# Keys and values of the first attention from unsplit float32 operands, in a one-core two-block transformer kernel

## Chip, cores and metric

The kernel runs on one core of one Trainium2 chip. The metric is the device time of one execution in microseconds (us), as the median of several runs. TensorE is called PE here, its weight loads PEld, VectorE DVE, ScalarE ACT, GpSimd POOL, and SyncE, which issues most DMAs, SP.

## What is computed

Two transformer blocks over 256 tokens of width 1024, all in float32. The first has two layers: a latent attention with 16 heads (its inputs come from two low-rank latents, 768 wide for the queries, 256 wide for keys and values) and a block attention. The second block has gated linear attention and grouped attention side by side, and then a mixture of 64 experts, of which each token uses two. The change is in the latent attention:

```python
h = x @ w_in
c_q, c_kv, k_rope, gate = jnp.split(h, [Q_LORA, Q_LORA + KV_LORA, Q_LORA + KV_LORA + ROPE_A], axis=-1)
q = (rms_norm(c_q, q_norm) @ w_uq).reshape(B, S, H_A, NOPE_A + ROPE_A)
kv = (rms_norm(c_kv, kv_norm) @ w_ukv).reshape(B, S, H_A, NOPE_A + V_A)
k_nope, v = kv[..., :NOPE_A], kv[..., NOPE_A:]
```

`rms_norm(c_kv) @ w_ukv` is a product of 256 x 256 by 256 x 2048.

## The kernel before

**Projections.** All dense projections but the last (`w_out_2`) use split operands: a float32 value is written as a high part in the reduced format fp32r plus a low part, also in fp32r, and one product becomes three matmuls (high x high, high x low, low x high). Weights are split in two pieces for each block: ACT casts the high part (`split_hi`, L832), DVE subtracts it from the whole to give the low part (`split_lo`, L1215), in place in the ring slot. Activations are split as they leave PSUM after being transposed. For the latents this is `latents_to_hi` on ACT (L883 to L886) and `latents_to_lo` on DVE (L1312). `w_out_2` is the exception: `project` (L1929) multiplies float32 by float32 in one instruction for each chunk of 128 rows, with tiles of 128x128 stationary and 128x512 moving.

**Jobs.** A job is one block of columns for one tile of 128 tokens; it fills one of two PSUM banks, which ACT or DVE must have emptied from the job before last (`proj_in_sbuf`). Around the change the order is written out by hand on each engine. PE does eight query jobs (`mla_w_uq`), then eight key-value jobs (`mla_w_ukv`, `project_keys`, L1954 to L1966, matmuls at L1964); after each job it transposes the heads of the job two before (`query_heads`, `key_heads`, four transposes, L1905). Then comes the first attention (L1990 scores, L1992 causal mask, L1905 transposes, L2020 values), which starts when all transposed keys are in SBUF (`xt_ready`).

**Beside it.** ACT empties each key-value job with two copies (L914, L916) and, after jobs 0, 2 and 4, casts a piece of the output weights `mla_w_o`. DVE copies each transposed group of keys out of PSUM (`heads_out`, L1174), and after groups 1 to 6 it computes half a piece of the low part of `mla_w_o` (L1215, 128x1024). The split of the `mla_w_ukv` weights stands earlier in both programs: two ACT casts and two DVE subtractions beside query jobs 4 and 5.

**Loads.** SP loads weight blocks into four ring slots; a block is issued when the last job of the block four before is done on PE (L575). Later it loads the experts, each when PE has used what stood in the slot (L584 gate and up, L588 down).

Of the kernel before, what the change touches and what calls it, by code (L numbers as in the profile page):

```python
# [22 lines left out]
F32R = mybir.dt.float32r  # L23
# [3 lines left out]
P = 128  # L27
D = 1024
SEQ = 256
# [6 lines left out]
Q_LORA, KV_LORA = 768, 256  # L36
# [23 lines left out]
FRONT = 4  # L60
FRONT_SLOT = (4, 0, 2, 3)
SLOT = 4096
# [32 lines left out]
def block_of(job):  # L95
    name, b, _ = job
    first = min(i for i, x in enumerate(BLOCKS) if x[0] == name)
    return first if name == "mla_w_ukv" else first + b
# [4 lines left out]

SPLIT = [n for n, block in enumerate(BLOCKS) if block[0] != "w_out_2"]


HI_AREA = dict(zip(SPLIT, ("ring5", "ring1", "heads", "ring5", "ring1",
                           "query", "ring5", "ring1", "rest", "latents",  # L110
                           "ring5", "ring1",
                           "heads", "values", "ring5", "ring1",
                           "heads", "ring5", "ring1", "ring5",
# [75 lines left out]
def build(nc, t):  # L189

    where, const_cols = const_layout()
    with ExitStack() as ctx:
# [36 lines left out]
        def within_spare(name, shape, at, dt=F32):  # L229
            return nc.alloc_sbuf_tensor_at(name, shape, dt, offset=spare_at + 4 * at)  # L230
# [22 lines left out]
        query_hi = [shared(f"query_hi{n}", [P, 1152], qk_at + 4 * 1152 * n) for n in range(2)]  # L253
        latent_hi = shared("latent_hi", [P, Q_LORA // P, SEQ], val_at)
        latent_lo = shared("latent_lo", [P, Q_LORA // P, SEQ], qk_at + 4 * 4096)
        key_latent_hi = within_spare("key_latent_hi", [P, KV_LORA // P, SEQ], SLOT + 2752, F32R)
        key_latent_lo = within_spare("key_latent_lo", [P, KV_LORA // P, SEQ], SLOT + 3264, F32R)
        heads_hi = [shared(f"heads_hi{n}", [P, SLOT // 2], qk_at + 4 * (4096 * n + 2048)) for n in range(2)]
        values_hi = [shared(f"values_hi{n}", [P, SLOT // 2], at) for n, at in enumerate((qk_at, val_at))]
        stage_hi = [shared(f"stage_hi{n}", [P, SLOT // 2], at) for n, at in enumerate((qk_at + 4 * 6144, stage_at))]  # L260
# [229 lines left out]
        def slot_of(b):  # L490
            return FRONT_SLOT[b % FRONT]
# [276 lines left out]
        def _(act):  # L768
# [54 lines left out]
            def split_hi(b, piece, chunks=range(4)):  # L823

                k, w, _, hi = piece_of(b, piece)
                if piece == 0 and chunks[0] == 0:
                    act.wait_ge(block_landed[b % FRONT], 16 * (b // FRONT + 1))
                    earlier = [x for x in SPLIT if x < b and HI_AREA[x] == HI_AREA[b]]
                    if earlier:
                        act.wait_ge(proj_in_psum, LAST_JOB[earlier[-1]] + 1)  # L830
                if BLOCKS[b][0] != "w_in_2":
                    last = nc.scalar.copy(hi, w)  # L832
                else:
                    n = BLOCKS[b][3]
                    for c in chunks:
                        gain = gain_cols[:, GAIN_N1 + 4 * piece + c:GAIN_N1 + 4 * piece + c + 1]
                        last = nc.scalar.mul(hi[:, n * c:n * c + n], w[:, n * c:n * c + n], gain)
                if chunks[-1] == 3:
                    last.then_inc(hi_ready, 1)
# [35 lines left out]
            def latents_to_hi(tile):  # L875

                for half in range(2):
                    n = TR["latents"] + 2 * tile + half
                    act.wait_ge(tr_in_psum, n + 1)
                    src = tr_bank[n % 2][:].rearrange("p (c s) -> p c s", s=P)  # L880
                    at = slice(tile * P, tile * P + P)
                    if half == 0:
                        last = nc.scalar.copy(latent_hi[:, 0:4, at], src)  # L883
                    else:
                        nc.scalar.copy(latent_hi[:, 4:6, at], src[:, 0:2, :])
                        last = nc.scalar.copy(key_latent_hi[:, :, at], src[:, 2:4, :])  # L886
                    last.then_inc(x_hi_drained, 1)

            for (_, _, tile), src in drained([("mla_w_in", 3, tile) for tile in range(TILES)], 1):
# [7 lines left out]
            for n, job in enumerate([("mla_w_uq", b, tile) for b in range(4) for tile in range(TILES)]):  # L897
                if n in (0, 2):
                    split_whole(block_of(("mla_w_uq", 2 + n // 2, 0)))
                if n in (4, 5):  # L900
                    split_hi(block_of(("mla_w_ukv", 0, 0)), n - 4)
                if n == 6:
                    split_hi(block_of(("mla_w_o", 0, 0)), 0)
                if n >= 4:
                    act.wait_ge(tr_in_psum, TR["q_a"] + n - 3)
                src = start_job(job)
                nc.scalar.mul(stage[:, n % 4, :].rearrange("p (h d) -> p h d", h=4)[:, :, 0:QKD],
                              src[:, 0:4 * QKD].rearrange("p (h d) -> p h d", h=4), SCALE_A).then_inc(proj_in_sbuf, 1)
# [235 lines left out]
        def _(dve):  # L1144
# [60 lines left out]
            def split_lo(b, pieces=(0, 1), chunks=range(4)):  # L1205

                for piece in pieces:
                    k, w, lo, hi = piece_of(b, piece)
                    dve.wait_ge(hi_ready, k + 1)
                    n = BLOCKS[b][3]  # L1210
                    if BLOCKS[b][0] != "w_in_2":
                        if len(chunks) < 4:
                            at = slice(n * chunks[0], n * (chunks[-1] + 1))
                            w, lo, hi = w[:, at], lo[:, at], hi[:, at]
                        last = nc.vector.tensor_tensor(lo, w, hi.bitcast(F32), ALU.subtract)  # L1215
                    else:
                        for c in chunks:
                            gain = gain_cols[:, GAIN_N1 + 4 * piece + c:GAIN_N1 + 4 * piece + c + 1]
                            at = slice(n * c, n * c + n)
                            last = nc.vector.scalar_tensor_tensor(lo[:, at], w[:, at], gain, hi[:, at].bitcast(F32),  # L1220
                                                                  ALU.mult, ALU.subtract)
                    if chunks[-1] == 3:
                        last.then_inc(split_ready, 1)
# [77 lines left out]
            def latents_to_lo(tile):  # L1301

                for half in range(2):
                    n = tr[0]
                    dve.wait_ge(x_hi_drained, 4 + 2 * tile + half + 1)
                    src = tr_bank[n % 2][:].rearrange("p (c s) -> p c s", s=P)
                    at = slice(tile * P, tile * P + P)
                    parts = ([(latent_lo[:, 0:4, at], src, latent_hi[:, 0:4, at])] if half == 0 else
                             [(latent_lo[:, 4:6, at], src[:, 0:2, :], latent_hi[:, 4:6, at]),
                              (key_latent_lo[:, :, at], src[:, 2:4, :], key_latent_hi[:, :, at])])  # L1310
                    for lo, whole, hi in parts:
                        last = nc.vector.tensor_tensor(lo, whole, hi.bitcast(F32), ALU.subtract)  # L1312
                    last.then_inc(tr_in_sbuf, 1)
                    tr[0] += 1
# [45 lines left out]
            for n in range(8 + LAG):  # L1360
                if n < 8:
                    q_a_rope(n)
                if n >= LAG:
                    heads_out(q_a, n - LAG, 4, P)
                if n - LAG >= 4:
                    i = n - LAG - 4
                    nc.vector.tensor_copy(
                        stage[:, i, :].rearrange("p (h d) -> p h d", h=4)[:, :, NOPE:QKD],
                        key_rope[:, i % 2:i % 2 + 1, :].to_broadcast([P, 4, ROPE])).then_inc(key_rope_placed, 1)
                if n in (0, 2):  # L1370
                    split_lo(block_of(("mla_w_uq", 2 + n // 2, 0)))
                if n in (4, 5):
                    split_lo(block_of(("mla_w_ukv", 0, 0)), (n - 4,))
                if n == 6:
                    split_lo(block_of(("mla_w_o", 0, 0)), (0,))

# [518 lines left out]
        def _(pe):  # L1895
# [58 lines left out]
            def project_keys(part, tile):  # L1954

                n = JOB["mla_w_ukv", part, tile]
                k, _, lo, hi = piece_of(block_of(("mla_w_ukv", 0, 0)), part // 2)
                pe.wait_ge(split_ready, k + 1)
                pe.wait_ge(proj_in_sbuf, n - 1)
                columns = slice(512 * (part % 2), 512 * (part % 2) + 512)  # L1960
                for c in range(2):
                    at = (slice(None), c, slice(tile * P, tile * P + P))
                    for x, w in ((key_latent_hi, hi), (key_latent_hi, lo), (key_latent_lo, hi)):
                        last = nc.tensor.matmul(proj_bank[n % 2][:], x[at], w[:, c, columns],  # L1964
                                                start=(c == 0 and w is hi and x is key_latent_hi),
                                                stop=(c == 1 and x is key_latent_lo))  # L1966
                last.then_inc(proj_in_psum, 1)

            def project_whole(job):
# [618 lines left out]
```

## Time and profile before

| what | value |
|---|---|
| runs | 1369.59, 1371.21, 1372.81 us; median 1371.21 |
| the profiled execution | 1371.29 us, of which the span of instructions is 1369.5 us |
| PE busy | 1033.0 us, 75% |
| DVE busy | 455.4 us, 33% |
| ACT busy | 298.4 us, 22% |
| DMA | 464.35 MB, mean 339 GB/s |
| chain that ended last | DMA 50%, PE 40%, DVE 6%, ACT 1% |

The time falls in two parts: about 475 us of attention and projections, with PE busy nearly all the time, and about 895 us of experts, bound by the loading of their weights. Matmuls are pipelined in the profile: a matmul's duration is longer than the distance to the next one, and what a run of them costs is read from the distance of the starts or from the chain.

### The profile page before, as it was taken

The page shows a single profiled execution, that of the slowest core. Times are in us where ns is not written, and L with a number is a line of the kernel's source. Part 1 is how long each engine was busy: PE and PEld are TensorE (multiplying, and loading weights), DVE is VectorE, ACT ScalarE, POOL GpSimd, SP SyncE. Part 2 cuts the span into 40 slices and gives each one's busy share as a digit, 9 for nine tenths or more (in the row PEclk, how much of TensorE's full clock was granted, in tenths as well). Part 3 has the DMA queues.
Part 4 walks back from the last instruction along what each step waited for, and adds up shares of the span by engine and source line. Part 5 has one row for each costly group of instructions (what it writes and reads, how often), then busy time and mean ns, then how long its engine had stood idle before and what let it go on. Part 6 is the DMA issues. An engine that isn't in the chain of part 4 may idle for free.

```text
span 1369.5 us, 21789 instructions
## 1 busy us (share of the span) xinstructions
PE 1033.0 (75%) x9296; PEld 666.8 (49%) x9296; DVE 455.4 (33%) x1009; ACT 298.4 (22%) x627; POOL 36.1 (3%) x34
## 2 busy tenths in 40 slices
PE   8999999999999978475665657567566766647565
PEld 6997788878775544242332323234232333324232
DVE  4786785787953422011111101111110111111112
ACT  5654352644731211000100101101000110100000
POOL 0000101011101000000000000000000000000000
PEclk9999999999999999887988979888887988988898
DMA  9562354415575899999999999999999999999996
GB/s 328 155 232 70 133 169 161 156 32 180 181 311 200 332 430 426 423 428 428 423 428 427 425 427 427 425 427 426 426 426 426 426 425 427 427 424 427 427 424 266
DMA packets 71237, 464.35 MB, mean 339 GB/s; under 512 B 6874, under 2 KB 15892, under 8 KB 38548
## 3 DMA queue, kind: packets, MB, share of 16 engines
q1 hardware_dynamic: 69312, 458.90, 82.0%
q10 hardware_dynamic: 1876, 4.75, 1.0%
q8 instruction: 35, 0.57, 0.2%
q14 instruction: 14, 0.11, 0.0%
HBM read 462.59 MB, written 1.05 MB: 339 GB/s over the span
## 4 chain that ended last, share of the span: by engine, by line
DMA 50%; PE 40%; DVE 6%; ACT 1%; SPq 1%; issue 1%; POOL 0%; DVEq 0%; ACTq 0%
DMA ring<-in_w_up 48%; PE bank L1948 15%; PE bank L2425 13%; PE bank L1905 3%; PE bank L1929 2%; DMA ring<-in_w_down 2%; PE bank L1990 2%; PE bank L2020 2%; DVE ring_lo L1215 1%; SPq L584 1%; PE bank L2054 1%; PE bank L2445 1%; DVE qk L1174 1%; DMA res<-in_x 1%; DVE ring_lo L1220 1%
## 5 line engine op out<-in xcount | busy, mean ns | idle before, releaser
L2425 PE MATMUL bank<-ring,expert_area 128*32 128x256 f32 x3840 | 309.9, 489 | 219.1 <-DMA ring<-in_w_up 219.1
L2425 PEld LDWEIGHTS bank<-ring,expert_area 128*32 128x32 f32 x3840 | 143.5, 135 | 378.1 <-DMA ring<-in_w_up 239.0
L1948 PE MATMUL bank<-ring_lo,xt_hi 128*128 128x512 f32 (+3 forms) x576 | 182.9, 386 | 0.6 <-DVE small L1446 0.4
L1792 DVE TENSOR_TENSOR expert_area<-expert_area,bank 128x128 f32<-128x128 f32 x64 | 18.3, 286 | 459.7 <-ACT expert_area L1105 459.7
L1105 ACT ACTIVATE expert_area<-bank 128x128 f32<-128x128 f32 x64 | 17.8, 278 | 609.2 <-PE bank L2425 609.2
L2445 PE MATMUL bank<-ring,consts 128*32 128x256 f32 x1952 | 118.2, 382 | 27.1 <-DVE consts L1794 26.9
L1948 PEld LDWEIGHTS bank<-ring_lo,xt_hi 128*128 128x128 f32 x576 | 104.2, 188 | 20.3 <-issue 3.3
L2445 PEld LDWEIGHTS bank<-ring,consts 128*32 128x32 f32 x1952 | 60.0, 109 | 67.5 <-DVE consts L1794 20.1
L1948 PE MATMUL bank<-ring_lo,xt_lo 128*128 128x512 f32 (+2 forms) x240 | 91.2, 380 | 0.0
L1798 DVE COPY consts<-bank 32x256 f32<-32x256 f32 x63 | 26.5, 421 | 130.8 <-PE bank L2445 130.8
L2514 PE MATMUL bank<-consts,expert_area 128*128 128x512 f32 x120 | 55.1, 602 | 16.2 <-DVE consts L1799 16.2
L1109 ACT COPY consts<-bank 32x256 f32<-32x256 f32 x63 | 22.8, 361 | 203.7 <-PE bank L2445 203.7
L1215 DVE TENSOR_TENSOR ring_lo<-ring,ring_lo 128x2048 fp32r<-128x2048 f32 (+3 forms) x32 | 55.8, 1765 | 15.8 <-ACT ring_lo L832 15.6
L2407 PEld LDWEIGHTS bank<-consts,wide 128*128 128x128 f32 x480 | 56.0, 192 | 7.2 <-issue 7.2
L2407 PE MATMUL bank<-consts,wide 128*128 128x128 f32 x480 | 56.0, 275 | 0.0
L2437 PE MATMUL bank<-consts,expert_area 128*128 128x128 f32 x64 | 21.0, 329 | 46.0 <-DVE expert_area L1792 46.0
L1782 DVE TENSOR_TENSOR expert_area<-bank,pick_gain 128x512 f32<-128x512 f32 x32 | 22.2, 692 | 94.0 <-PE bank L2407 92.5
L1948 PEld LDWEIGHTS bank<-ring_lo,xt_lo 128*128 128x128 f32 x240 | 45.1, 188 | 8.4
L759 POOL TENSOR_TENSOR rstd<-var,power 128x1 f32<-128x1 f32 (+3 forms) x15 | 17.3, 1159 | 1091.4 <-DVE var L1881 909.6
L832 ACT CAST ring_lo<-ring 128x2048 fp32r<-128x2048 f32 (+2 forms) x28 | 45.2, 1657 | 0.2 <-DMA ring<-in_mla_w_o 0.2
L2437 PEld LDWEIGHTS bank<-consts,expert_area 128*128 128x128 f32 x64 | 8.9, 139 | 74.1 <-DVE expert_area L1792 74.1
L1990 PE MATMUL bank<-qk 128*128 128x256 f32 (+2 forms) x160 | 42.0, 384 | 3.5 <-DVE qk L1174 2.7
(319 smaller groups left out, 1257.2 us busy)
## 6 DMA issues: line engine op xcount, KB each, us to landing
ring<-in_w_down SPq DMA_DIRECT2D x60, 2048.0 KB, 25.0
ring<-in_w_gate SPq DMA_DIRECT2D x59, 2048.0 KB, 18.5
ring<-in_w_up SPq DMA_DIRECT2D x58, 2048.0 KB, 23.1
ring<-in_moba_w_kv SPq DMA_DIRECT2D x4, 2048.0 KB, 8.4
ring<-in_moba_w_in SPq DMA_DIRECT2D x4, 2048.0 KB, 8.2
ring<-in_w_in SPq DMA_DIRECT2D x3, 2048.0 KB, 8.3
ring<-in_mla_w_uq SPq DMA_DIRECT2D x4, 1152.0 KB, 5.9
ring<-in_mla_w_o SPq DMA_DIRECT2D x2, 2048.0 KB, 7.9
```

Of the source, the lines that this page charges most:

```text
L832: last = nc.scalar.copy(hi, w)
L1215: last = nc.vector.tensor_tensor(lo, w, hi.bitcast(F32), ALU.subtract)
L1905: last = nc.tensor.transpose(tr_bank[n % 2][0:cols, P * i:P * i + rows], x, ident[0:rows, 0:rows])
L1929: last = nc.tensor.matmul(proj_bank[n % 2][:, 0:width], xt[:, c, tile * P:tile * P + P], w[:, c, :], start=(c == 0), stop=(c == kc - 1))
L1948: last = nc.tensor.matmul(dst, x[at], w[:, c, :], start=(piece == 0 and c == 0 and w is hi and x is x_hi), stop=(piece == 1 and c == per - ...
L1990: last = nc.tensor.matmul(dst[:, 0:keys], lhs, rhs, start=True, stop=not causal)
L2020: last = nc.tensor.matmul(out_bank[m // 8 % 2][:, HD * (h % 8):HD * (h % 8) + HD], probs_t[:, m % 2, P * k:P * k + P], values(h, k), start ...
L2407: last = nc.tensor.matmul(bank[c // 4][:, P * (c % 4):P * (c % 4) + P], routed[:, tile, c, :], onehot[:, tile, :], start=(tile == 0), stop ...
L2425: last = nc.tensor.matmul(hidden_in[SLOTS * j:SLOTS * j + SLOTS, :], picked[:, c, SLOTS * i:SLOTS * i + SLOTS], both[:, :, c, j // 2, j % ...
L2437: nc.tensor.transpose(hidden_t_in, hidden, ident).then_inc(hidden_t_in_psum, 1)
L2445: last = nc.tensor.matmul(down_in[SLOTS * j:SLOTS * j + SLOTS, :], hidden_t[:, SLOTS * k:SLOTS * k + SLOTS], w[k][:, 256 * j:256 * j + 256 ...
L2514: nc.tensor.matmul(final_sum[tile][half][:], back[:, P * tile:P * tile + P], expert_out[:, 512 * half:512 * half + 512], start=False, stop ...
```

## The change

`mla_w_ukv` is no longer among the split blocks, so its two ACT casts and two DVE subtractions go, and so do the high and low tiles of the key-value latents: ACT's copy at L886 now writes the whole float32 value to one tile, and DVE's subtraction for the low part (one of the forms of L1312) is dropped. Each key-value job then has two float32 matmuls in place of six fp32r ones, reading the weights as they landed in the ring; it waits for the landing of the block instead of its split.

```diff
-SPLIT = [n for n, block in enumerate(BLOCKS) if block[0] != "w_out_2"]
+SPLIT = [n for n, block in enumerate(BLOCKS) if block[0] not in ("mla_w_ukv", "w_out_2")]
...
-        key_latent_hi = within_spare("key_latent_hi", [P, KV_LORA // P, SEQ], SLOT + 2752, F32R)
-        key_latent_lo = within_spare("key_latent_lo", [P, KV_LORA // P, SEQ], SLOT + 3264, F32R)
+        key_latent = within_spare("key_latent", [P, KV_LORA // P, SEQ], SLOT + 2752)
...
-                        last = nc.scalar.copy(key_latent_hi[:, :, at], src[:, 2:4, :])
+                        last = nc.scalar.copy(key_latent[:, :, at], src[:, 2:4, :])
...
-                if n in (4, 5):
-                    split_hi(block_of(("mla_w_ukv", 0, 0)), n - 4)
...
-                             [(latent_lo[:, 4:6, at], src[:, 0:2, :], latent_hi[:, 4:6, at]),
-                              (key_latent_lo[:, :, at], src[:, 2:4, :], key_latent_hi[:, :, at])])
+                             [(latent_lo[:, 4:6, at], src[:, 0:2, :], latent_hi[:, 4:6, at])])
...
-                if n in (4, 5):
-                    split_lo(block_of(("mla_w_ukv", 0, 0)), (n - 4,))
...
                 n = JOB["mla_w_ukv", part, tile]
-                k, _, lo, hi = piece_of(block_of(("mla_w_ukv", 0, 0)), part // 2)
-                pe.wait_ge(split_ready, k + 1)
+                b = block_of(("mla_w_ukv", 0, 0))
+                w = ring[:, slot_of(b), :].rearrange("p (c n) -> p c n", c=2)
+                pe.wait_ge(block_landed[b % FRONT], 16 * (b // FRONT + 1))
                 pe.wait_ge(proj_in_sbuf, n - 1)
-                columns = slice(512 * (part % 2), 512 * (part % 2) + 512)
                 for c in range(2):
-                    at = (slice(None), c, slice(tile * P, tile * P + P))
-                    for x, w in ((key_latent_hi, hi), (key_latent_hi, lo), (key_latent_lo, hi)):
-                        last = nc.tensor.matmul(proj_bank[n % 2][:], x[at], w[:, c, columns],
-                                                start=(c == 0 and w is hi and x is key_latent_hi),
-                                                stop=(c == 1 and x is key_latent_lo))
+                    last = nc.tensor.matmul(proj_bank[n % 2][:], key_latent[:, c, tile * P:tile * P + P],
+                                            w[:, c, 512 * part:512 * part + 512], start=(c == 0), stop=(c == 1))
                 last.then_inc(proj_in_psum, 1)
```

## Rows read from the trace of the kernel before

**Rows 1.** The page, the span in 40 slices: PE busy and granted clock.
```profile
PE   8999999999999978475665657567566766647565
PEclk9999999999999999887988979888887988988898
```

**Rows 2.** Windows: stretch, length, busy of PE, PEld, DVE, ACT, POOL, clock, DMA.
```profile
58.00:87.00 29.00, 29.00 (x177) 28.74 (x176) 24.43 (x52) 16.04 (x18) 0.00 (x0) 1.00 0.75 259
...
87.00:101.50 14.50, 14.50 (x82) 12.06 (x81) 11.90 (x20) 10.03 (x20) 0.00 (x0) 1.00 0.43 146
101.50:105.80 4.30, 1.11 (x10) 0.67 (x8) 4.22 (x6) 1.61 (x3) 0.00 (x0) 0.90 0.75 253
105.80:111.90 6.10, 6.10 (x32) 5.66 (x32) 2.56 (x10) 2.75 (x12) 0.00 (x0) 0.51 0.79 214
111.90:149.00 37.10, 36.75 (x263) 32.28 (x263) 24.07 (x70) 17.95 (x55) 3.83 (x3) 1.00 0.08 30
...
475.00:1369.00 894.00, 576.46 (x6686) 299.78 (x6674) 133.31 (x366) 81.69 (x205) 1.04 (x2) 0.86 1.00 420
```

**Rows 3.** SP's waits: who waited for whom, us in total, times, longest.
```profile
SPq L584 <- PE bank L2425: 592.5, 57, 11.9
```

**Rows 4.** The chain, 86 to 107 us: start, duration, what.
```profile
86.90 1.39 PE bank L1964 x6
88.29 0.44 PE bank L1905 x4
88.72 1.41 PE bank L1964 x6
...
94.95 1.13 DVE ring_lo L1215
...
105.12 0.61 DVE qk L1174
```

**Rows 5.** The timeline of PE, 64 to 107 us: start, duration, instruction, [idle before].
```profile
86.30 0.60 PE L1905 MATMUL bank<-consts,stage 128*128 128x128 f32 x4
...
100.93 1.03 PE L1905 MATMUL bank<-consts,stage 128*128 128x128 f32 x8
102.40 0.63 PE L1905 MATMUL bank<-consts,stage 128*128 128x128 f32 x4 [0.44 <-DVE qk L1174]
105.78 0.79 PE L1990 MATMUL bank<-qk 128*128 128x128 f32 x2 [2.75 <-DVE qk L1174]
```

**Rows 6.** The timeline of DVE, 64 to 107 us.
```profile
94.26 0.69 DVE L1174 COPY qk<-bank 128x512 f32<-128x512 f32 x1 [1.13 <-PE bank L1905]
...
101.56 0.69 DVE L1174 COPY qk<-bank 128x512 f32<-128x512 f32 x1
```

**Rows 7.** The chain, 360 to 560 us: float32 matmuls of L1929, two records each.
```profile
435.80 3.44 PE bank L1929 x8
...
440.97 6.92 PE bank L1929 x16
```

**Rows 8.** The timeline of PE, 416 to 450 us: the first L1929 jobs.
```profile
418.33 7.13 PE L1929 MATMUL bank<-ring,xt 128*128 128x512 f32 x16
```

**Rows 9.** By tile latents_hi and key_latent_hi: the splits, ns min/median/max, first and last start.
```profile
L832 ACT CAST latents_hi<-ring x2: 1894/1898/1903, 74.1 to 76.3; 128x2048 fp32r<-128x2048 f32 x2
L1215 DVE TENSOR_TENSOR ring_lo<-ring,latents_hi x2: 2281/2282/2284, 78.0 to 81.7; 128x2048 fp32r<-128x2048 f32 x2
L1312 DVE TENSOR_TENSOR key_latent_lo<-bank,key_latent_hi x2: 414/415/416, 52.4 to 56.6; 128x256 fp32r<-128x256 f32 x2
```

**Rows 10.** The timeline of PE, 105.7 to 116 us: scores of four steps of the attention.
```profile
109.68 0.74 PE L1990 MATMUL bank<-qk 128*128 128x128 f32 x2
...
110.85 0.74 PE L1990 MATMUL bank<-qk 128*128 128x128 f32 x2
...
112.55 0.44 PE L1990 MATMUL bank<-qk 128*128 128x128 f32 x2
...
113.24 0.44 PE L1990 MATMUL bank<-qk 128*128 128x128 f32 x2
```

More of the change, by code:

```diff
@@ L102 @@
 LAST_JOB = [max(n for n, job in enumerate(JOBS) if block_of(job) == b) for b in range(len(BLOCKS))]
-SPLIT = [n for n, block in enumerate(BLOCKS) if block[0] != "w_out_2"]
+SPLIT = [n for n, block in enumerate(BLOCKS) if block[0] not in ("mla_w_ukv", "w_out_2")]
 HI_AREA = dict(zip(SPLIT, ("ring5", "ring1", "heads", "ring5", "ring1",
-                           "query", "ring5", "ring1", "rest", "latents",
+                           "query", "ring5", "ring1", "rest",
                            "ring5", "ring1",
```

## Prediction, made before the changed kernel was built

> **What bounds the kernel now.** I began with the page's slices [rows 1]: PE's busy share is 8 or 9 tenths for the first fourteen slices, so the place of the change (about 50 to 106 us, slices 2 to 4) lies where PE is nearly always at work. Then came the windows [rows 2]. Between 58 and 87 us, in the query jobs, PE is busy 29.00 of 29.00 us; between 87 and 101.5 us, in the key-value jobs, 14.50 of 14.50. From 101.5 to 105.8 us PE has 1.11 us of work and DVE 4.22: the attention waits for the last keys. From 105.8 to 111.9 us PE is full but at a granted clock of 0.51, which is the 1.2 GHz level; afterwards it is 1.00 (2.4 GHz) again. The experts, from 475 us on, are bound by loads: DMA share 1.00, PE busy 576.46 of 894 us. SP issues those loads as PE gives slots free [rows 3], so a shift of the whole front part moves the stream of loads, and the end, by as much. A microsecond lost on the path before 475 us is a microsecond lost.
>
> The chain [rows 4] names PE for the first four key-value jobs, with 1.39 to 1.41 us for six matmuls and 0.44 for four transposes, and DVE from 94.26 us on, with 1.13 us for half a piece of `mla_w_o` between copies. One could read from it that DVE bounds the later half. The timelines show more. DVE had waited 1.13 us for PE at 94.26 [rows 6], and it needs 0.69 + 1.13 = 1.82 us per group, while PE needs 1.39 + 0.44 = 1.83. At 101.56 DVE starts its copy of group 5 [rows 6]; PE began those transposes at 100.93 [rows 5], and a group of four lasts 0.60. PE and DVE are tied within 0.05 us, and whichever becomes slower sets the pace.
>
> **The change, part by part.**
>
> *Matmuls.* Removed: six fp32r matmuls per job, 1.40 us in the chain. Added: two float32 matmuls with the same tiles as L1929, 128x128 stationary and 128x512 moving. There, eight records take 3.44 us and sixteen take 6.92 [rows 7]. A float32 matmul leaves two records, so it costs 0.86 us, and a job 1.72. The highest reading is the first jobs' 7.13 us for sixteen [rows 8], which gives 1.78 per job. PE's time per job grows by 1.72 - 1.40 = 0.32 us (up to 0.38), and for eight jobs by 2.6 us (up to 3.0). In place: PE's eight jobs with their transposes run from 86.30 to 100.93 [rows 5], 14.63 us. With 1.72 + 0.43 for each they need 17.2 us, also 2.6 more. The transposes of group 5 would begin at about 103.5.
>
> A rule of the Trainium skill (FP8 and Floating Point Precision, TensorE Precision Notes) prices this otherwise: a true FP32 product takes four passes through the array. Two of them are then eight passes against the six of before, and if every pass cost what an fp32r one does in the chain (1.40 / 6 = 0.233 us), the job would take 1.87 us and the sum 3.7 us. The trace disagrees in size, since 0.86 is 3.7 of those passes. The sum goes by the rows.
>
> *Who is late next.* PE's period becomes 2.15 us and DVE's stays 1.82, so DVE waits some 0.3 us in every group and PE alone sets the pace. From group 5 on, DVE has its copies and two more halves of `mla_w_o` between them, in program order. Before, this tail took from 101.56 to 105.78, 4.22 us, with PE's last transposes inside it, held 0.44 us for a DVE copy, and then 2.75 us of idle PE [rows 5]. Nothing in the tail changes, so it moves as a whole: the attention begins at about 108.4 instead of 105.78. The last ACT copies precede the last transposes as before, shifted too.
>
> *Splits.* Removed on ACT: two casts of 1.90 us, 3.8 us. Removed on DVE: two subtractions of 2.28 us and two of 0.415, 5.4 us [rows 9]. I take the gain on the path as nothing. They lie at 74 to 84 and 52 to 57 us; PE has no idle time between 58 and 101.5 [rows 2], and the tie with DVE after 94 us starts from a DVE that had already caught up and waited [rows 6]. What covers them is PE's own work. If that cover were missing, 5.4 us would be the most that could come back. The copy at L886 stays, with another output type; I take no change.
>
> *Waits.* The wait for the split becomes a wait for the landing of the weights. ACT cast them from 74.1 us on [rows 9], so they had landed 12 us before PE's first use at 86.7. Nothing queues behind it. No DMA is added or removed. SP's next load into that ring slot waits for the last key-value job and goes 2.6 us later, as its users do.
>
> **Sum.** Matmuls +2.6, splits 0, tail 0, waits 0. The profiled execution took 1371.29 us (span 1369.5 and 1.8 around it), so it would be 1373.9; it stands 0.1 above the median of the three runs, 1371.21, and from that the forecast is **1373.8 us**, 0.19% more. What a measurement of this kernel can tell from no change is about 0.2%, 2.7 us. This forecast lies just inside that.
>
> **Rivals.**
>
> *The low clock moves less than the work (+1.5 to 0).* In the one execution seen, the attention's first 6.1 us run at half clock after the pause. A step there takes 110.85 - 109.68 = 1.17 us against 0.69 at full clock (112.55 to 113.24) [rows 10]; over 6.1 us that is about 2.5 us lost. The pause will be as long as before but 2.6 us later. If the clock comes back near the same moment, 111.9, only 3.5 of the 6.1 us are slow and 1.1 us comes back: +1.5, 1372.7. If it doesn't fall at all, 2.5 come back: 1371.3. For it: the fall is a threshold effect of a pause of only 2.75 us. Against: the pause and the work around it are the same, and before's three runs already spread over 3.2 us. The Trainium skill (TensorE: Matmul & The Clock Gate, Part 1) says that the gate's window runs free and isn't reset by the kernel's start; by that rule the moment differs from run to run in both kernels, and on average nothing comes back. No run here shows that yet.
>
> *Float32 costs more here than in L1929: the other side, slower beyond 0.2%.* The place is L1964, between the weights of one job and the transposes. The price is the worst row, 0.38 per job, +3.0 us or 1374.2; and, by every pass at fp32r spacing, 0.47 per job, +3.7 us or 1374.9. It decides from a job of over 1.74 us. For it: the first L1929 jobs read high [rows 8], and that record holds pipeline overlap. Against: sixteen records in 6.92 us a little later [rows 7]. The rule of four passes belongs here, and I give it a third of this case's chance.
>
> *DVE and ACT were the bound after all (faster).* The chain's 11 us on DVE speaks for it, and 9.2 us of their work goes. If the two query-side subtractions had delayed everything on DVE after them, up to 4.6 us could return, against the 2.6 of PE: -2.0, 1369.2. Against: DVE's waits for PE before 94.26, and a PE without idle time.
>
> *The change doesn't do what it says:* a float32 matmul that ran as one pass would give 8 x (1.40 - 0.47) = -7.4 us. L1929 is the same instruction and shows 0.86. Hardly 1 in 100.
>
> **Chances.** Forecast (+2.2 to +2.9) 0.53; clock 0.27; dearer float32 0.13; DVE and ACT 0.07. The forecast sits 0.15 us under the limit, and a median of runs that spread over 3.2 us falls on either side: I count 0.23 of its 0.53 as slower, 0.30 as same. The clock case is same, with 0.01 as faster. The dearer float32 gives 0.12 slower. The third gives 0.04 faster, 0.03 same. In sum: slower 0.35, same 0.60, faster 0.05.
>
> Range: below, the clock case's end at 1371.3 less 0.6 for the runs' own spread, 1370.7; above, 1374.9 and 0.3 more, 1375.2. What is outside is the third rival and strays, under 2 in 10.
>
> **What would show it.** In the profile after: L1964 with 32 matmul records for eight jobs, 1.72 us a job in the chain; no L832 or L1215 on `mla_w_ukv`; the transposes of group 5 at 103.5; DVE idle before each key copy about 0.3 us, released by PE, until group 5; the attention's first score at 108.3 to 108.5; the start of the steady expert loads as much later. Wrong would be a job distance other than 2.15 us, idle time of PE before 103 us, a first score before 107 or after 109, or a low-clock stretch of another length than 6 us. The last alone would give the first rival.

## The result, and the profile after

| | before | after |
|---|---|---|
| median of 20 runs each | 1372.09 us | 1374.28 us |
| lowest to highest | 1369.30 to 1373.66 | 1371.76 to 1376.65 |
| ratio after / before | | 1.0020, 95% interval 1.0013 to 1.0026 |
| profiled execution, span | 1369.5 us | 1372.5 us |

The change costs about 2.2 us by the medians, and 1.8 to 3.6 us by the interval of the ratio: a small loss, clear of zero, just at the 0.2% that the prediction took for its limit.

The page of the changed kernel, its busy times. DVE is 4.7 us less busy than before and ACT 3.4 us less, and PE is 6.1 us more. Of these 6.1 us, 5.5 lie after 475 us, in the experts (576.46 us before, 581.94 in the window below), where the change has no work; the profile doesn't say where they come from:

```profile
span 1372.5 us, 21751 instructions
...
PE 1039.1 (76%) x9280; PEld 663.9 (48%) x9280; DVE 450.7 (33%) x1005; ACT 295.0 (21%) x625; POOL 36.1 (3%) x34
```

The chain of the changed kernel from 86 us on (start, duration, what). It answers to [rows 4]. Every job is now 1.72 us of matmuls and 0.44 of transposes, and PE holds the chain through all eight jobs. DVE comes in only at 103.88, for the tail:

```profile
86.60 1.72 PE bank L1956 x4
88.32 0.43 PE bank L1899 x4
88.75 1.72 PE bank L1956 x4
...
101.69 1.72 PE bank L1956 x4
103.41 0.45 PE bank L1899 x4
103.86 0.02 issue
103.88 0.69 DVE qk L1171
104.57 1.13 DVE ring_lo L1212
105.70 0.60 DVE qk L1171
106.30 1.13 DVE ring_lo L1212
107.44 0.61 DVE qk L1171
108.05 0.04 issue
108.09 0.80 PE bank L1981 x2
```

The timeline of PE (start, duration, instruction, idle before it). It answers to [rows 5]: transposes of group 5 at 103.24 instead of 100.93, the last ones at 104.72 instead of 102.40, the first score of the attention at 108.09 instead of 105.78. The two pauses are the same to the hundredth, 0.44 and 2.75 us:

```profile
86.00 0.60 PE L1899 MATMUL bank<-consts,stage 128*128 128x128 f32 x4
...
103.24 1.04 PE L1899 MATMUL bank<-consts,stage 128*128 128x128 f32 x8
104.72 0.63 PE L1899 MATMUL bank<-consts,stage 128*128 128x128 f32 x4 [0.44 <-DVE qk L1171]
108.09 0.80 PE L1981 MATMUL bank<-qk 128*128 128x128 f32 x2 [2.75 <-DVE qk L1171]
```

The timeline of DVE, which answers to [rows 6]. Where the profile of before shows no idle time between copies and halves, DVE now waits 0.33 us for PE before each copy of groups 2 to 5:

```profile
97.41 0.69 DVE L1171 COPY qk<-bank 128x512 f32<-128x512 f32 x1 [0.33 <-PE bank L1899]
...
103.88 0.69 DVE L1171 COPY qk<-bank 128x512 f32<-128x512 f32 x1 [0.33 <-PE bank L1899]
```

The windows (stretch, length, busy of PE, PEld, DVE, ACT, POOL, granted clock, DMA share, GB/s), which answer to [rows 2]. PE is still without idle time until 104 us, and the experts are bound by loads as before:

```profile
58.00:87.00 29.00, 29.00 (x175) 28.54 (x174) 20.60 (x50) 12.50 (x16) 0.00 (x0) 1.00 0.72 259
87.00:104.00 17.00, 17.00 (x67) 9.20 (x66) 11.48 (x21) 10.13 (x19) 0.00 (x0) 1.00 0.36 124
...
475.00:1369.00 894.00, 581.94 (x6703) 301.20 (x6703) 133.55 (x368) 81.71 (x205) 1.05 (x2) 0.86 1.00 421
```

How the 3.0 us between the two spans come about: PE's first projection waits for the input, which landed some tenths earlier in this execution, and PE's second projection begins at 21.89 us instead of 22.21. The eight jobs bring 2.6 us, so the first score is 2.3 us later. The first expert load is issued at 372.99 instead of 370.67, again 2.3 later. From there to the end it is 999.5 us against 998.8, 0.7 more.

### The profile page after: what moved, and what is told of

The parts are those of the page before. It is cut to its first block, busy times and chain, and to the rows that moved or that the text cites. A ratio compares the mean times of both kernels' runs of the same rounds, so it can differ in the third digit from the quotient of the medians.

```text
span 1372.5 us, 21751 instructions
## 1 busy us (share of the span) xinstructions
PE 1039.1 (76%) x9280; PEld 663.9 (48%) x9280; DVE 450.7 (33%) x1005; ACT 295.0 (21%) x625; POOL 36.1 (3%) x34
## 4 chain that ended last, share of the span: by engine, by line
DMA 49%; PE 42%; DVE 6%; ACT 1%; issue 1%; SPq 1%; POOL 0%; DVEq 0%; ACTq 0%
DMA ring<-in_w_up 46%; PE bank L1942 15%; PE bank L2416 14%; DMA spare<-in_w_up 3%; PE bank L1899 3%; PE bank L1923 2%; PE bank L1981 2%; PE bank L2011 2%; PE bank L1956 1%; SPq L583 1%; DVE ring_lo L1212 1%; PE bank L2436 1%; PE bank L2045 1%; DVE ring_lo L1217 1%; DMA res<-in_x 1%
## 5 line engine op out<-in xcount | busy, mean ns | idle before, releaser
L2416 PE MATMUL bank<-ring,expert_area 128*32 128x256 f32 x3840 | 313.8, 493 | 216.0 <-DMA ring<-in_w_up 216.0
```

What stands on the lines that cost most here:

```text
L2416: last = nc.tensor.matmul(hidden_in[SLOTS * j:SLOTS * j + SLOTS, :], picked[:, c, SLOTS * i:SLOTS * i + SLOTS], both[:, :, c, j // 2, j % ...
```

## The experiments

The granted clock turned out to differ between executions of one kernel. So beside the medians I read some moments from each profile: the start of PE's second projection (the reference point, since the landing of the input differs by some tenths between executions), the first score of the attention, the stretch at the low clock, and the issue of the first expert load. All are in us; the clock's moments are good to 0.1 or 0.2.

| kernel | second projection | first score | score minus projection | clock 0.50 from, to | load minus score |
|---|---|---|---|---|---|
| before | 22.21 | 105.78 | 83.57 | 104.9, 111.7 | 264.89 |
| after | 21.89 | 108.09 | 86.20 | 106.6, 113.5 | 264.90 |
| e1 unused splits | 22.15 | 108.36 | 86.21 | 107.9, 114.6 | 265.13 |
| e2 six, no DVE | 22.12 | 105.68 | 83.56 | 104.3, 111.1 | 264.89 |
| e3 two fp32r | 22.75 | 103.44 | 80.69 | 102.4, 109.3 | 264.73 |
| e4 a third float32 | 21.89 | 114.95 | 93.06 | none | 262.45 |
| e5 before, halves 1 | 21.84 | 104.28 | 82.44 | none | 262.40 |
| e6 before, halves 2 | 21.88 | 103.50 | 81.62 | none | 262.40 |
| e7 after, halves 2 | 21.81 | 106.06 | 84.25 | none | 262.59 |
| e8 after again | 22.23 | 108.44 | 86.21 | none | 262.50 |
| e9 before, filled | 23.43 | 107.00 | 83.57 | none | 262.58 |
| e10 before again | 21.82 | 105.38 | 83.56 | none | 262.74 |
| e11 as e6 | 22.25 | 103.88 | 81.63 | none | 262.51 |
| e12 as e7 | 22.42 | 106.64 | 84.22 | none | 262.47 |

The column "score minus projection" repeats to 0.03 us between kernels with the same work up to the attention, so it is a far finer scale than the medians. The rows are one profiled execution each.

### Are the splits worth anything on the path?

**e1**, the changed kernel with the removed split work back, unused (the edit shortened, against the changed kernel):

```diff
+                if n in (4, 5):
+                    nc.scalar.copy(latents_hi[n - 4]..., ring[...][:, :, at]).then_inc(unused_hi, 1)
...
+                    both = latents_hi[n - 4].rearrange("p (c n) -> p c n", c=2)
+                    nc.vector.tensor_tensor(both, ring[...][:, :, at], both.bitcast(F32), ALU.subtract)
...
+                        parts.append((key_rest[:, :, at], src[:, 2:4, :], key_latent[:, :, at]))
```

> The changed kernel, with the removed work of ACT and DVE put back as work that nobody reads: two ACT casts of 128x2048 and two DVE subtractions of the same size beside query jobs 4 and 5, and the two subtractions of 128x256 for the latents; about 3.8 us of ACT and 5.4 us of DVE. PE's matmuls are those of the changed kernel. Theory (the path is PE's, the splits were hidden): the same time as the changed kernel, about 2.5 us above the kernel before (+1.9 to +3.1), first score of the attention near 108.1 to 108.4 us. Rival (removing the splits gave something back, and the matmuls cost more than 2.6 us): slower than the changed kernel by over 1 us, so over 3.5 us above before.

Measured: ratio to before 1.0017 (1.0008 to 1.0026), +2.3 us, where the changed kernel has 1.0020. The first score came 86.21 us after the reference point, and 86.20 in the changed kernel. So the 9.2 us of ACT and DVE work that the change removes were worth nothing: put back, they cost nothing.

**e2**, PE's work as before, DVE's splitting gone. Both low products are left out, so the keys and values are not those of the kernel. The edit, shortened, against the changed kernel (ACT's casts of the weights are put back too):

```diff
                 for c in range(2):
-                    last = nc.tensor.matmul(proj_bank[n % 2][:], key_latent[...], w[:, c, 512 * part:512 * part + 512], ...)
+                    for turn in range(3):
+                        last = nc.tensor.matmul(proj_bank[n % 2][:], key_latent[...], w[:, c, columns], ...)
```

> PE's work as before, DVE's splitting gone: each key-value job has six fp32r matmuls again, but all six multiply the high parts (the low parts are left out of the sum, so keys and values are other numbers, three times the high product); ACT still casts the weights, DVE subtracts nothing for them or for the latents. Theory: time of the kernel before within 0.7 us, since 5.4 us of DVE work lay beside PE; first score near 105.5 to 105.8 us. Rival (DVE was the bound): up to 4.6 us faster than before, first score between 101 and 104 us.

Measured: ratio 1.0000 (0.9991 to 1.0009), first score 83.56 us after the reference point, 83.57 in the kernel before. The same answer from the other side. The timeline of DVE in e2 shows it waiting for PE while it does only copies, 1.00 and 1.14 us before groups 0 and 1, against 1.00 and 1.13 in the kernel before. So the freed time was gone before the keys began, and from there on DVE's pace is the same:

```profile
92.31 0.69 DVE L1179 COPY qk<-bank 128x512 f32<-128x512 f32 x1 [1.00 <-PE bank L1907]
94.13 0.69 DVE L1179 COPY qk<-bank 128x512 f32<-128x512 f32 x1 [1.14 <-PE bank L1907]
```

Why removing DVE's work returns nothing can be read in the kernel before itself, and more sharply than the prediction read it. First two rows of PE's timeline, then three of DVE's:

```profile
95.45 0.60 PE L1905 MATMUL bank<-consts,stage 128*128 128x128 f32 x4
97.27 0.60 PE L1905 MATMUL bank<-consts,stage 128*128 128x128 f32 x4
```

```profile
96.08 0.69 DVE L1174 COPY qk<-bank 128x512 f32<-128x512 f32 x1
97.91 0.69 DVE L1174 COPY qk<-bank 128x512 f32<-128x512 f32 x1
...
103.30 0.69 DVE L1174 COPY qk<-bank 128x512 f32<-128x512 f32 x1
```

The transposes end at 96.05 and 97.87, and each copy starts 0.03 to 0.04 us later; for the group at 101.56 it is again 0.03. Behind group 5 it is PE that waits for DVE, and the copies follow at 103.30 and 105.03, 1.73 us apart instead of 1.82. So DVE alone needs 1.73 us per group and PE 1.83: PE set the pace of these groups, with about 0.1 us to spare on DVE, although the chain names DVE. Only the tail from 101.56 on is DVE's.

### Is PE's time in these jobs on the path one to one?

**e4**, a third float32 matmul in each job, against the changed kernel (the second chunk is counted twice, so keys and values are other numbers):

```diff
-                for c in range(2):
+                for turn, c in enumerate((0, 1, 1)):
```

> The changed kernel with a third float32 matmul in each key-value job (the second chunk is added twice, so keys and values are other numbers). PE's job grows by 0.86 us, eight jobs by 6.9 us. Theory (PE's time in these jobs is on the path one to one, to the end): first score near 115 us, time 9.4 us above before (8.5 to 10). Rival (later stages or the stream of expert loads take up part of a shift): clearly under 8.5 us above before, with the first score as late as said.

Measured: median 1380.69 us, 8.6 above before; ratio 1.0061 (1.0047 to 1.0075), +6.5 to +10.3 us. The first score came at 114.95 us, and counted from the reference point 9.49 later than before (93.06 - 83.57), where 9.5 was expected. The median of these five runs is at the rival's limit of 8.5, but the trace doesn't show a shift being taken up: from the first score to the first expert load it is 262.5 us, as in every execution whose clock did not fall, and that fall is what differs from 264.89. Set beside the one profile of before that did not fall either (e10), the spans are 1376.5 and 1367.2 us, 9.3 apart, and from the first expert load to the end both take 999.1.

**e3**, two fp32r matmuls in each job, so PE needs only 0.9 us per job (both low products and DVE's splitting are left out, as in e2). The edit against e2:

```diff
-                    for turn in range(3):
+                    for turn in range(1):
                         last = nc.tensor.matmul(proj_bank[n % 2][:], key_latent[...], w[:, c, columns], ...)
```

> Two fp32r matmuls per key-value job in place of six or of two float32 ones (only high times high; both low products are left out, so keys and values are less exact), ACT casts kept, DVE splitting gone. PE needs 0.47 + 0.44 = 0.91 us per job. Theory (before, PE and DVE were tied; with PE much faster, DVE's copies and halves of the output weights, 0.61 + 1.13 us per group, set the pace): DVE's list from the end of its query work near 88 us is 11 copies of 0.61, 6 halves of 1.13 and small ones, 14 us, so the first score comes near 102 to 103 us and the time is 2.5 to 4 us below before, plus up to 2.5 us if the clock stays up after the pause. Rival (PE alone is the path at any speed): 7.4 us below before, first score near 98.4 us.

Measured: ratio 0.9982 (0.9972 to 0.9991), -2.5 us; first score at 103.44, 2.88 us earlier than before from the reference point, and 2.87 earlier than e2, which differs from it in PE's matmuls alone. PE has 7.4 us less to do and the first score gains 2.9. The chain of e3 (start, duration, what) shows DVE in an unbroken row from 92.3 us to the attention:

```profile
92.30 0.69 DVE qk L1179
92.99 1.13 DVE ring_lo L1220
94.12 0.60 DVE qk L1179
94.72 1.13 DVE ring_lo L1220
...
102.79 0.61 DVE qk L1179
103.40 0.04 issue
103.44 0.79 PE bank L1991 x2
```

A pair takes 1.73 us here, as in the tail of before. The first score stands at 103.44 because this execution's reference point is late (22.75 against 22.21); counted from it, it would be at 102.9 on the scale of before, inside the estimate of 102 to 103. Together, e3 and e4 show how near the two engines are: slower matmuls are paid in full, while of 7.4 us of faster ones 2.9 come back, and then DVE is the bound.

### The tail, and a kernel that is faster than both

The six halves of the low part of `mla_w_o` stand between DVE's key copies, two of them behind group 5. **e5** moves them one group earlier in the kernel before (`if n <= 5`, after groups 0 to 5). **e6** moves them two places in the kernel before, and **e7** does the same in the changed one. The edit of e6 and e7:

```diff
                 heads_out(k_a, n, 4, P)
-                if 1 <= n <= 6:
-                    piece = (n + 1) // 2
-                    split_lo(block_of(("mla_w_o", piece // 2, 0)), (piece % 2,), range(2) if n % 2 else range(2, 4))
+                if n <= 4:
+                    piece = (n + 1) // 2 + 1
+                    split_lo(block_of(("mla_w_o", piece // 2, 0)), (piece % 2,), range(2) if n % 2 else range(2, 4))
```

(and the first half after the last query copy, not shown).

> The kernel before, with DVE's six halves of the low part of the output weights placed one key group earlier (after groups 0 to 5 instead of 1 to 6), so that one half instead of two stands between the copy of group 5 and the start of the attention. Nothing is added or left out. Theory (the tail after group 5 is DVE's: copy, half, copy, half, copy): first score 1.1 us earlier, near 104.6 us, PE's last idle stretch 1.6 us instead of 2.75; time 1.1 us below before, and up to 2.6 us more if the shorter pause no longer lets the granted clock fall. Rival (the halves delay DVE earlier and PE waits for it there): first score within 0.5 us of before.

Measured: ratio 0.9985 (0.9976 to 0.9994), -2.1 us. First score 1.13 us earlier (82.44 against 83.57), as expected, and no fall of the clock in its profile.

> The kernel before, with the six halves two places earlier (one after the last query copy, then after groups 0 to 4), so that none stands behind group 5. Theory: first score 2.0 us earlier, near 103.8 us, PE's last idle stretch about 0.7 us, the granted clock stays at 1.00 and the slow first steps of the attention (2.5 us) go as well: 4 to 5 us below before. Rival (PE and DVE are tied here in the kernel before, so the moved halves stall PE by as much): under 1.5 us below before.

Measured: median 1367.09 us, ratio 0.9974 (0.9964 to 0.9985), -3.6 us (-4.9 to -2.1), or 4.1 by the medians: just under or in the 4 to 5 expected, and clear of the rival's 1.5. First score 1.95 us earlier (81.62). The timeline of PE in e6, with the pause of 2.75 us down to 0.78 and the first scores at full speed:

```profile
102.09 0.63 PE L1907 MATMUL bank<-consts,stage 128*128 128x128 f32 x4 [0.44 <-DVE qk L1174]
103.50 0.49 PE L1992 MATMUL bank<-qk 128*128 128x128 f32 x2 [0.78 <-DVE qk L1174]
```

> The changed kernel with the same reordering: halves after the last query copy and after groups 0 to 4. Theory: 2.0 us off the tail and the clock stays up, so 4 to 5 us below the changed kernel and about 2 us below before; the distance to the reordered kernel without the change stays 2.3 to 2.7 us, since PE's eight longer jobs are what the change costs. Rival (the reordering gains more on the changed kernel, where DVE has slack): the distance between the two reordered kernels is under 1.5 us.

> The changed kernel once more on the chip of these runs, as their reference: 2.0 to 3.0 us above before. In the profile the granted clock falls once in the pause before the attention, at a moment that is not the same as in the first profile relative to PE's last transposes, if the moment of the fall is not tied to the program.

Measured: e7 ratio 1.0001 (0.9992 to 1.0010), so even with before where 2 us less was expected; e8 1.0021 (1.0011 to 1.0030), +2.9 us, and no fall of the clock in its profile, where one was expected. So the reordering takes 2.7 us off the changed kernel by the ratios, less than the 4 to 5 expected, and 3.4 us by the medians. The distance between the two reordered kernels was 3.9 us of median, more than the 2.3 to 2.7 of the theory. The second pair was sent to narrow it.

> The kernel before with the six halves two places earlier, again, beside the changed kernel with the same order, to narrow the distance between the two: 3.3 to 4.5 us below before.

> The changed kernel with the six halves two places earlier, again. Theory: 2.3 to 2.9 us above the reordered kernel without the change, so 0.6 to 2.2 us below before; the first pair of runs gave 3.9 us between the medians, and if that stands, the eight jobs cost more than 2.6 us once the tail is gone.

Measured: 1367.46 us, ratio 0.9971 (0.9960 to 0.9982), and 1370.56 us, ratio 0.9993 (0.9984 to 1.0002). The distance is 3.1 us by the medians, just over the 2.3 to 2.9 expected. In the traces the first scores of the two orders lie 2.63 us apart (e6, e7) and 2.59 (e11, e12), and those of the kernels before and after 2.63. That is the price of the eight jobs, with the tail or without it. The medians show 0.5 to 1.3 us more. By the means of the runs the distances are 3.4 us (give or take 1.2) and 2.9 (0.7), so both hold 2.6 and the excess isn't shown. The time from the first expert load to the end varied from 998.4 to 1001.4 us over all profiles, and e7's profile was the slowest with 1001.4. Whether anything of it belongs to the change stays open.

### The clock

> The kernel before, with three float32 matmuls of 128x512 (0.86 us each, the identity times constants, into a score bank that nobody reads yet) between PE's last key transposes and the wait for the last keys. They fill 2.6 us of the 2.75 us pause and add nothing to the path. Theory (in the executions whose granted clock falls after the pause, that costs 2.4 us, and the fall comes from the pause): first score as before, near 105.8 us, clock 1.00 throughout, first expert load 262.4 us after the first score instead of 264.9; median 1.2 to 2.4 us below before, by how often the clock falls there. Rival (the fall has nothing to do with the pause): no change.

```diff
+            for _ in range(3):
+                nc.tensor.matmul(score_bank[0][:], ident, consts[:, 0:512], start=True, stop=True)
             xt_ready()
```

Measured (**e9**): median 1369.56 us, ratio 0.9984 (0.9975 to 0.9993), -2.2 us; the spread of its eleven runs is 1.6 us (1369.10 to 1370.73), where the eleven of e10, the unchanged program beside them, spread over 3.8 (1368.86 to 1372.66). The timeline of PE in e9, with the fill in the pause:

```profile
103.63 0.63 PE L1905 MATMUL bank<-consts,stage 128*128 128x128 f32 x4 [0.44 <-DVE qk L1174]
104.09 2.74 PE L2113 MATMUL bank<-consts 128*128 128x512 f32 x6
107.00 0.49 PE L1990 MATMUL bank<-qk 128*128 128x128 f32 x2 [0.17 <-DVE qk L1174]
```

The first score of this one execution stands at 107.00 because its start was late (the second projection at 23.43, after a stretch at a granted clock of 0.51 from 8 to 11.5 us); from there to the first score it is 83.57 us, exactly as before, so the fill costs nothing.

> The kernel before itself, for a second profile: does its granted clock fall in the pause in this execution too? Theory (the moment is not tied to the program, and with a pause of 2.75 us most executions fall): first score within 0.4 us of 105.8; first expert load 264.9 us later if the clock fell, 262.4 if not. Time the same as before.

Measured (**e10**): ratio 0.9995 (0.9986 to 1.0004). The clock did not fall in its profile: first score at 105.38, 83.56 after the reference point, and first load 262.74 us later. So the same program falls in one execution and not in another. The changed kernel did both too. Two windows of its first profile, where the clock falls to and leaves 0.50, and the one of e8 over the same pause and the scores behind it:

```profile
106.50:107.00 0.50, 0.00 (x0) 0.00 (x0) 0.50 (x1) 0.00 (x0) 0.00 (x0) 0.72 1.05 410
...
113.50:114.00 0.50, 0.50 (x7) 0.49 (x6) 0.11 (x1) 0.16 (x2) 0.00 (x0) 0.96 0.00 0
```

```profile
105.50:108.40 2.90, 0.19 (x2) 0.00 (x0) 2.88 (x4) 0.29 (x1) 0.00 (x0) 1.00 0.99 357
108.40:112.00 3.60, 3.56 (x30) 3.17 (x30) 2.35 (x10) 2.24 (x12) 0.00 (x0) 1.00 1.14 333
```

And the first scores of e8 in PE's timeline: the distance is 0.33 us, against 0.64 after the fall (109.43 to 110.07 in the changed kernel's first profile):

```profile
108.44 0.49 PE L1981 MATMUL bank<-qk 128*128 128x128 f32 x2 [2.75 <-DVE qk L1171]
...
108.82 0.44 PE L1981 MATMUL bank<-qk 128*128 128x128 f32 x2
...
109.15 0.44 PE L1981 MATMUL bank<-qk 128*128 128x128 f32 x2
```

In the table, all eight profiles with the full pause of 2.75 us are of the kernels before, after, e1 to e4, e8 and e10; five fell, three did not. None of the six with the pause shortened or filled fell. If the pause made no difference and five of eight were the usual share, six without a fall would come up less than once in 300 times, so the pause is the cause as far as these few profiles can show. A fall costs 2.4 us between first score and first load (264.9 against 262.5).

## Why the prediction was right, point by point

*What bounds the stretch: PE and DVE tied.* Right in its use, not quite in its reading. PE's slower jobs are paid in full (e4), DVE's removed work returns nothing (e2), and with PE's work cut to half DVE's row is the bound (e3). But the 1.82 us that the prediction gave DVE per group was PE's period, with a short wait for PE hidden in it: DVE needs 1.73, and PE set the pace of the kernel before as well. The forecast didn't suffer, since the change makes PE slower.

*Matmuls, +2.6.* The term was right. A job's matmuls take 1.72 us in every one of the eight, from the rows of L1929, and the price by the count of passes at fp32r spacing (1.87) did not occur. Counted from the reference point, the first score moved by 86.20 - 83.57 = 2.63 us, from 2.59 to 2.65 over all pairs. The rule of the Trainium skill (FP8 and Floating Point Precision, TensorE Precision Notes) of four passes for a true FP32 product is not contradicted: 0.86 us is four times 0.215. No run here shows the passes themselves. What doesn't hold is that an fp32r matmul here, at 0.233, sets the price of one such pass. The rival of dearer float32, with its worst row of 1.78, falls as well.

*Splits, 0.* Right, by e1 and e2, to a hundredth of a microsecond at the first score.

*Who is late next, and the tail.* Right: DVE waits 0.33 us in groups 2 to 5 where 0.3 was foretold (1.33 and 1.46 before groups 0 and 1, where no half stands ahead of the copy), and the tail moved as a whole, with pauses of 0.44 and 2.75 us. The first score at 108.09 lies 0.2 us below the named 108.3 to 108.5, by the 0.3 us that this execution's reference point is earlier.

*Waits and loads, 0.* Right as far as shown: first expert load minus first score is 264.9 in both.

*Sum.* 1373.8 forecast, 1374.28 measured, and the difference of 2.6 against 2.2 by medians and 2.7 by the ratio. The forecast's absolute value was 0.5 us low: the three runs that it started from had their median 0.9 us under that of twenty, and the difference it added was 0.4 above the one of the medians. That the two partly cancel is luck; the measure of the forecast is the 2.6 us, which the first scores show as 2.63.

*The clock rival.* Its mechanism exists but isn't tied to the change. I had set two outcomes for the changed kernel, as if the kernel before always fell. Both kernels do either. The prediction also took a low stretch of other than 6 us in the attention for the sign of this rival; the changed kernel's first profile has 5.4 us of it (108.09 to 113.5) and its second has none, but as the second profile of before has none either, the sign didn't tell the kernels apart. The price named, 2.5 us, was measured as 2.4. The Trainium skill (TensorE: Matmul & The Clock Gate, Part 1) says that the gate's window isn't reset by the kernel's start. By that rule the fall differs between executions, and the traces agree: the low clock began 1.9 us after the last transposes in before, 1.3 in after, 2.3 in e1 (104.9, 106.6 and 107.9, against ends at 103.0, 105.35 and 105.6), or not at all. Whether the share of executions that fall is the same in both kernels was not measured; with one fall in two profiles of each, nothing more can be said.

*DVE and ACT as the bound (faster)* falls by e2: by its interval at most 1.2 us of the 4.6 could have come back, and at the first score it was 0.01.

## What to carry to other kernels

Where two engines share a stretch in lockstep, the chain of waits can name the one that isn't the bound: here it named DVE for groups that PE paced. Compare the periods of both before pricing an edit, and take each from a place where that engine doesn't wait for the other. Here making the busier one slower is paid in full and relieving the other is worth nothing. And look at what stands in an engine's queue behind the last item that a stage waits for: moving six halves of work that nobody needs yet saved 3.6 us where the change itself cost 2.6.

## What the runs showed of the hardware

A pause of 2.75 us in PE's work, after a short stretch with 0.44 us of idle time, let the granted clock fall in five of eight profiled executions, for 6.7 to 6.9 us each time. With the pause filled by idle matmuls the eleven runs spread over 1.6 us against 3.8 in e10, and the seven of e11 over 1.8. But the eleven of e7, whose profile shows no fall in the pause, spread over 4.3, so that this one event makes most of the spread is not shown. A float32 matmul of 128x512 leaves two records of 592 ns at a distance of 430 ns, and their weight loads take 190 ns each. DVE's copies and halves of `mla_w_o` follow each other every 1.73 us in the rows when nothing is waited for, and 1.82 when each copy is released by PE; the profile shows no idle time in either case.
